# An eight-core encoder trunk: the static order of the first layer's work is laid out with other durations and priorities

## The diff under test

Assumed durations and wished times change. Each score job gets 0.1 us over its columns, each PV 0.13 us; scores are wished 20 us ahead of the exponentials of the step and value products 12.5 us ahead (before: with them, and 1.5 us behind). The tile spans grow from 24(t+1)+12 to 26(t+1)+14 us, attention is wished from 300 us and not 275, and the pieces are set at chosen fractions of the tiles and no longer every 53 us. Six of the input weight blocks and the caches wait for the fourth x block; the history and gate caches load apart, behind the fifth. The output weights wait for the last PV of tile 0, the memory query weights for the second of tile 1. In layer 1 three small transposes are put behind the first products.

```diff
--- before.py
+++ after.py
@@ -205,10 +205,12 @@
 LAST_STEP = {(t, c): g for g, (t, c, b) in enumerate(STEPS)}
 PIECES = [(4096, 64)] + [(p * 256, 256) for p in range(16)]
 LASTP = len(PIECES) - 1
-ATT_AT = 275.0
+ATT_AT = 300.0
 EARLY = (0, SMP, 1)
-SPAN_OF = [24.0 * (t + 1) + 12 for t in range(NTILE)]
+SPAN_OF = [26.0 * (t + 1) + 14 for t in range(NTILE)]
 STARTS = [ATT_AT + sum(SPAN_OF[:t]) for t in range(NTILE + 1)]
+PIECE_IN = [1.4, 2.3, 3.0, 3.5, 4.0, 4.5, 5.0, 5.4, 5.8, 6.2, 6.55, 6.9, 7.2, 7.5, 7.75, 8.02, 8.02]
+piece_at = lambda p: STARTS[int(PIECE_IN[p])] + (PIECE_IN[p] % 1) * SPAN_OF[min(7, int(PIECE_IN[p]))]
 LOC0 = [8, 9, 10, 0, 4, 1, 5, 2, 6, 3, 7]
 
 
@@ -244,10 +246,11 @@
 
     blocks = [6, 7, 8, 9, 10, 11, 12, 1, 2, 0]
     for i, blk in enumerate(blocks):
-        o.add('POOL', ('win0', blk), 0.9, -90 + i, [], mb=0.05 if blk == 6 else 1.05 if blk > 6 else 2.1)
-    o.add('POOL', ('kcs',), 0.9, -70, [], mb=2.1)
-    o.add('POOL', ('vcs',), 3.0, -69, [], mb=2.1)
-    o.add('SP', ('cols',), 1.5, -5, [], mb=0.1)
+        o.add('POOL', ('win0', blk), 0.9, -90 + i, [('xl', 3)] if i > 3 else [], mb=0.05 if blk == 6 else 1.05 if blk > 6 else 2.1)
+    o.add('POOL', ('kcs',), 0.9, -70, [('xl', 3)], mb=2.1)
+    o.add('POOL', ('vcs',), 3.0, -69, [('xl', 3)], mb=2.1)
+    o.add('SP', ('cols',), 3.5, -5, [], mb=0.1)
+    o.add('SP', ('hist',), 7.0, -2, [('xl', 4)], mb=0.1)
     for k in ('colsA', 'colsB'):
         o.add('PE', (k,), 0.3, -20, [('cols',)], banks=[(k,)])
         o.add('ACT', (k + 'e',), 0.4, -20, [(k,)], frees=[(k,)])
@@ -277,7 +280,7 @@
     o.add('ACT', ('fl', t), 0.25, at, [('fe', t)], table='exp')
     o.add('DVE', ('lf', t), 0.2, at, [('fl', t)])
     o.add('SP', ('lfo', t), 0.2, at + 3, [('lf', t)], mb=0.02)
-    o.add('PE', ('cum', t), 0.5, at + 5, [('lf', t), ('cols',)], banks=[('cum', t)])
+    o.add('PE', ('cum', t), 0.5, at + 5, [('lf', t), ('hist',)], banks=[('cum', t)])
     o.add('DVE', ('cm', t), 3.0 if t == SMP else 1.2, at + 5, [('cum', t), ('cm', prev)], frees=[('cum', t)])
 
 
@@ -292,7 +295,7 @@
         o.add('PE', ('h', t, cc), PE_US(8, n), a, x_done(t) + [('win0', 7 + w)], banks=[('h', t, cc)])
         o.add('ACT', ('he', t, cc), ACT_US(n), a + 1.8, [('h', t, cc), ('cgm',) + own], frees=[('h', t, cc)])
         o.add('PE', ('cg', t, cc), PE_US(8, n), a + 1.9, x_done(t) + [('win0', 8 + w)], banks=[('cg', t, cc)])
-        o.add('DVE', ('cgm', t, cc), DVE_US(n) + 0.35, a + 3.7, [('cg', t, cc), ('he', t, cc), ('cgm', prev, cc), ('cvx',) + own], frees=[('cg', t, cc)])
+        o.add('DVE', ('cgm', t, cc), DVE_US(n) + 0.35, a + 3.7, [('hist',)] * (t == SMP) + [('cg', t, cc), ('he', t, cc), ('cgm', prev, cc), ('cvx',) + own], frees=[('cg', t, cc)])
         o.add('ACT', ('ca', t, cc), ACT_US(n), a + 4.5, [('cgm', t, cc), ('bgm',) + own, ('colsBe',)])
         o.add('DVE', ('cvx', t, cc), 2 * DVE_US(n) + 0.1, a + 5.2, [('ca', t, cc)])
         o.add('PE', ('bg', t, cc), PE_US(8, n), a + 4, x_done(t) + [('win0', 9 + w)], banks=[('bg', t, cc)])
@@ -348,29 +351,28 @@
     ends = [('cum', 7), ('cum', SMP), ('so_', 7), ('scat', 7)]
     for t in range(NTILE):
         a = STARTS[t] - 5
-        o.add('DVE', ('bias', t), 0.9, a, [('cm', 7)] + (ends + [('lfo', 7)] * t if t < 2 else [('exp', LAST_STEP[t - 2, 3], 1)]))
+        o.add('DVE', ('bias', t), 0.9, a, [('cm', 7)] + (ends + [('lfo', 7), ('exp', LAST_STEP[0, 2], 1)] * t if t < 2 else [('exp', LAST_STEP[t - 2, 3], 1)]))
         if t:
             o.add('ACT', ('fac', t), 0.25, a, [('bias', t)] + ([('scl', t - 2, 3)] if t > 2 else []), table='exp')
     for g, (t, c, b) in enumerate(STEPS):
-        at = STARTS[t] + SPAN_OF[t] * (c * (4 * t + 4) + b) / (16.0 * t + 16)
+        at = STARTS[t] + SPAN_OF[t] * (c * (4 * t + 4) + b) / (16.0 * t + 16) - 20
         d = b - 4 * t
         n = 512 - max(0, d) * 128
-        pe_t = n / 2400.0 + 0.02
         kt, blk = b // 4, b % 4
-        o.add('PE', ('S', g), pe_t + (0.3 if d >= 0 else 0.0), at, [('qe', t, c), ('kxe', kt, blk)] + ([('bias', t)] if d >= 0 else []) + ([('exp', g - 2, 1)] if g >= 2 else []),
+        o.add('PE', ('S', g), n / 2400.0 + 0.1 + (0.0 if d < 0 else 0.22 if d == 3 else 0.36), at, [('qe', t, c), ('kxe', kt, blk)] + ([('bias', t)] if d >= 0 else []) + ([('exp', g - 2, 1)] if g >= 2 else []),
               banks=[('s', g, 0), ('s', g, 1)])
         for e_ in range(2):
-            o.add('ACT', ('exp', g, e_), ACT_US(n) + 0.06, at, [('S', g), ('bias', t)] + ([('PV', g - 4)] if g >= 4 else ends), frees=[('s', g, e_)], table='exp')
-        o.add('PE', ('PV', g), 2 * pe_t, at + 1.5, [('exp', g, 1), ('exp', g, 0), ('kv', STGIDX['vt', kt, blk])] + ([('PV', g - 1)] if g else []) +
+            o.add('ACT', ('exp', g, e_), ACT_US(n), at + 20, [('S', g), ('bias', t)] + ([('PV', g - 4)] if g >= 4 else ends), frees=[('s', g, e_)], table='exp')
+        o.add('PE', ('PV', g), n / 1200.0 + 0.13, at + 7.5, [('exp', g, 1), ('exp', g, 0), ('kv', STGIDX['vt', kt, blk])] + ([('PV', g - 1)] if g else []) +
               ([('scl', t, c)] if d == 0 and t > 0 else []), banks=[('o', t, c), ('den', t, c)] if b == 0 else [])
         if d == -1:
-            o.add('DVE', ('scl', t, c), 2 * DVE_US(512), at + 1, [('PV', g), ('fac', t)])
+            o.add('DVE', ('scl', t, c), 2 * DVE_US(512), at + 21, [('PV', g), ('fac', t)])
         if d == 3:
             k = 4 * t + c
-            o.add('ACT', ('dln', t, c), ACT_US(512), at + 2, [('PV', g)] + ([('cat',) + divmod(k - 2, 4)] if k >= 2 else []), frees=[('den', t, c)], table='exp')
-            o.add('ACT', ('dex', t, c), ACT_US(512), at + 2, [('dln', t, c)], table='exp')
-            o.add('DVE', ('cat', t, c), DVE_US(512), at + 3, [('dex', t, c)] + ([('cso', k - 2)] if k >= 2 else ends), frees=[('o', t, c)])
-            o.add('SP', ('cso', k), 0.3, at + 8, [('cat', t, c)], mb=0.13)
+            o.add('ACT', ('dln', t, c), ACT_US(512), at + 22, [('PV', g)] + ([('cat',) + divmod(k - 2, 4)] if k >= 2 else []), frees=[('den', t, c)], table='exp')
+            o.add('ACT', ('dex', t, c), ACT_US(512), at + 22, [('dln', t, c)], table='exp')
+            o.add('DVE', ('cat', t, c), DVE_US(512), at + 23, [('dex', t, c)] + ([('cso', k - 2)] if k >= 2 else ends), frees=[('o', t, c)])
+            o.add('SP', ('cso', k), 0.3, at + 28, [('cat', t, c)], mb=0.13)
 
 
 def memory_jobs(o):
@@ -384,8 +386,8 @@
     o.add('POOL', ('mvl', 0), 0.9, at + 2, xd, mb=2.1)
     o.add('POOL', ('kmsl',), 0.9, at + 3, [('cvo', 7, 2), ('cvo', 7, 3)], mb=0.5)
     o.add('POOL', ('mvsl',), 0.9, at + 3, xs, mb=0.5)
-    o.add('POOL', ('wout0',), 1.5, at + 5, cd, mb=4.2)
-    o.add('POOL', ('mq0',), 0.9, at + 6, cd, mb=2.1)
+    o.add('POOL', ('wout0',), 1.5, at + 5, cd + [('PV', LAST_STEP[0, 3])], mb=4.2)
+    o.add('POOL', ('mq0',), 0.9, at + 6, cd + [('PV', LAST_STEP[1, 1])], mb=2.1)
     for mb in range(2):
         o.add('PE', ('memT', mb), 0.6, at + 15, [('mst',)], banks=[('memT', mb)])
         o.add('ACT', ('memTe', mb), ACT_US(1024), at + 15, [('memT', mb)] + cd, frees=[('memT', mb)])
@@ -421,7 +423,7 @@
 
     for p, (c0, n) in enumerate(PIECES):
         t = (p - 1) // 2
-        a = max(ATT_AT + 110 + 53 * p, STARTS[t + 1] + 4) if p else ATT_AT + 110
+        a = piece_at(p)
         if p:
             o.add('SP', ('pc', p), 0.6, a - 12, [('cso', 4 * t + c) for c in range(4)] + [('cvo', t, c) for c in range(4)] + ([('pmq', p - 2, k) for k in range(2)] if p >= 2 else []) + MEM_DONE,
                   mb=0.5)
@@ -430,7 +432,7 @@
         ln0, ln1 = ('P', p, 0), ('P', p, 1)
         pair = lambda k: 2 * PE_US(k, n)
         for j in range(4):
-            in_halves(o, ('pwo', p, j), pair(8), a + 2.5 * j, src + [('wout0',)], ('pr', ln0, j))
+            in_halves(o, ('pwo', p, j), pair(8), a + 2.5 * j, src + [('px', p), ('wout0',)], ('pr', ln0, j))
             o.add('DVE', ('pres', ln0, j), DVE_US(2 * n), a + 2.5 * j + 2, [('pwo', p, j), ('px', p)], frees=[('pr', ln0, j)])
         piece_norm_jobs(o, ln0, n, a + 10)
         for c in range(8):
@@ -608,17 +610,17 @@
     o.add('POOL', ('mo1',), 1.0, base + 12, [('dn', last, 5)], mb=2.1)
     o.add('POOL', ('kms1',), 0.9, base - 35, fin(21), mb=0.5)
     o.add('POOL', ('mvs1',), 0.9, base + 11, [('dn', last, 3)], mb=0.5)
-    o.add('SP', ('gws',), 1.5, base - 39, fin(21), mb=0.5)
+    o.add('SP', ('gws',), 1.5, base - 39, fin(21), mb=4.0)
     o.add('SP', ('bs2l',), 0.3, base - 38, fin(17), mb=0.5)
     o.add('SP', ('bvb',), 0.3, base - 45, fin(19), mb=0.5)
     o.add('SP', ('mk1',), 0.6, base + 11, [('dn', last, 3)], mb=0.5)
     o.add('POOL', ('tril',), 2.5, base - 30, [('gws',)])
     for j in range(2):
-        o.add('PE', ('wsT', j), 0.6, base - 20, [('tril',)], banks=[('wsT', j)])
+        o.add('PE', ('wsT', j), 0.6, base - 20, [('tril',), ('v', 0, 2, 0)], banks=[('wsT', j)])
         o.add('ACT', ('wsTo', j), ACT_US(512), base - 19, [('wsT', j)], frees=[('wsT', j)])
```

(6 more changed lines are left out.)

## What the kernel has to compute

```python
def even_projections(x, w_in, b_f):
    bn, t = x.shape[:2]
    z = x @ w_in
    q, k, v, f, h, bg, cg = jnp.split(z, EVEN_SPLITS, axis=-1)
    hs = (bn, t, FOX_HEADS, FOX_HEAD_DIM)
    logf = jax.nn.log_sigmoid(f.astype(jnp.float32) + b_f.astype(jnp.float32))
    return q.reshape(hs), k.reshape(hs), v.reshape(hs), logf, cg * h, bg
...
        s = jnp.einsum('bqhd,bkhd->bhqk', qb, k, preferred_element_type=jnp.float32) * scale
        s = s + (cq[..., :, None] - c_t[..., None, :])
        qpos = start + jnp.arange(Q_BLOCK)
        s = jnp.where(kpos[None, :] <= qpos[:, None], s, -jnp.inf)
        p = jax.nn.softmax(s, axis=-1)
        return jnp.einsum('bhqk,bkhd->bqhd', p.astype(v.dtype), v)
...
            conv = bg * causal_short_conv(hist, conv_w[e])
            mix_p = jnp.concatenate([att, conv], axis=-1) @ w_out_even[e]
...
        yp = post_norm(yp, mix_p, ln_g[layer, 0], ln_b[layer, 0])
        mk, mv = memory_kv(mem_prompt, mem_w_k[layer], mem_w_v[layer])
        yp = post_norm(yp, memory_attention(yp, mk, mv, mem_w_q[layer], mem_w_o[layer]), ln_g[layer, 1], ln_b[layer, 1])
        yp = post_norm(yp, swiglu(yp, ffn_w_gate[layer], ffn_w_up[layer], ffn_w_down[layer]), ln_g[layer, 2], ln_b[layer, 2])
```

## The kernel as it stood

| what | before |
|---|---|
| time, median of 3 runs (lowest to highest) | 4314.7 us (4307.8 to 4405.2) |
| profiled execution: its time / span of its slowest core | 4314.4 / 4312.8 us |
| busy over the span: TensorE, ScalarE, VectorE, GpSimd | 90%, 48%, 41%, 28% |
| matmuls: products by the common helper L894, FFN down L1202 | 2187.1, 625.0 us |
| matmuls of attention: S L1045, PV L1073 and L1075 | 223.0, 235.2 and 227.1 us |
| ScalarE exponentials L1432 | 678.3 us in 1152 |
| TensorE idle, from 400 to 1500 us (attention) | 139.9 us |
| TensorE idle, 0 to 100 us / 300 to 400 us | 39.8 / 32.2 us |
| mean granted TensorE clock of the eight cores | 0.951 to 0.957 |

### Its profile

The page is one execution under the profiler, slowest core; times in us unless marked ns, Lnnn a source line. Parts: engine busy times, 40 slices in busy tenths (PEclk is TensorE's granted clock), DMA queues, the critical chain, the costliest instruction groups (busy, mean ns, idle before and its releaser), DMA issues.

```text
span 4312.8 us, 71780 instructions; the slowest of 8 cores (4280.3 to 4312.8 us)
## 1 busy us (share of the span) xinstructions
PE 3873.6 (90%) x24982; PEld 2167.2 (50%) x24982; DVE 1773.6 (41%) x2702; ACT 2048.7 (48%) x3712; POOL 1198.8 (28%) x1183
## 2 busy tenths in 40 slices
PE   6996999888887777999999989888787999999998
PEld 3552344444333344666666655444444566666666
DVE  2552355455535433322232226777665222232222
ACT  2434766667666743322232225777775322233223
POOL 2000245454545533000100012554555101100010
PEclk8998999999988988999999999999898999999999
DMA  9667321111133345111112163212238611111110
GB/s 166 181 209 104 96 75 58 60 60 51 60 63 72 54 72 104 52 52 43 40 38 67 34 116 74 74 38 74 73 77 132 108 54 45 38 37 53 52 34 28
DMA packets 312084, 314.10 MB, mean 73 GB/s; under 512 B 25900, under 2 KB 279992, under 8 KB 310200
## 3 DMA queue, kind: packets, MB, share of 16 engines
q1 hardware_dynamic: 178504, 222.58, 16.3%
q0 software_dynamic: 133232, 86.92, 15.9%
HBM read 276.45 MB, written 119.94 MB: 92 GB/s over the span
## 4 chain that ended last, share of the span: by engine, by line
PE 74%; ACT 7%; DMA 7%; DVE 6%; issue 4%; POOL 3%; SPq 0%; DVEq 0%; ACTq 0%; POOLq 0%; another core or an unknown queue 0%
PE ps L894 43%; PE ps L1202 14%; ACT big L1432 4%; PE ps L1279 3%; PE ps L1073 3%; PE ps L1045 2%; PE ps L1075 2%; PE ps L1326 1%; PE ps L1288 1%; DVE big L1883 1%; DMA big<-win 1%; DVE big L1878 1%; DMA big<-fu 1%; DVE big L1931 1%; DMA cv_d<-big 1%
## 5 line engine op out<-in xcount | busy, mean ns | idle before, releaser
L894 PE MATMUL ps<-big 128*128 128x384 bf16 (+5 forms) x13224 | 2187.1, 323 | 98.7 <-DVE big L2016 26.4
L894 PEld LDWEIGHTS ps<-big 128*128 128x128 bf16 x13224 | 1248.9, 99 | 938.7 <-issue 200.4
L1432 ACT ACTIVATE big<-ps,big 128x512 bf16<-128x512 f32 (+3 forms) x1152 | 678.3, 648 | 250.7 <-PE ps L1045 163.2
L1202 PE MATMUL ps<-big 128*128 128x384 bf16 (+1 forms) x3872 | 625.0, 324 | 0.0
L1950 DVE TENSOR_TENSOR big<-ps,big 128x384 bf16<-128x384 f32 (+1 forms) x484 | 263.9, 551 | 828.2 <-PE ps L894 728.3
L1529 ACT ACTIVATE big<-ps 128x384 f32<-128x384 f32 (+1 forms) x484 | 233.1, 483 | 713.5 <-PE ps L894 677.4
L1202 PEld LDWEIGHTS ps<-big 128*128 128x128 bf16 x3872 | 379.4, 98 | 241.8 <-issue 0.5
L1538 ACT ACTIVATE big<-big 128x384 f32<-128x384 f32 (+1 forms) x352 | 172.3, 513 | 657.6 <-DVE big L1911 573.8
L1911 DVE SCALAR_TENSOR_TENSOR big<-big,ps 128x384 f32<-128x384 f32 (+1 forms) x352 | 188.1, 545 | 589.6 <-PE ps L1202 527.4
L2205 POOL TENSOR_TENSOR big<-big 128x384 bf16<-128x384 f32 (+1 forms) x176 | 178.3, 1017 | 791.1 <-DVE big L1911 789.5
L2245 POOL DMA_DIRECT2D big<-x x33 | 30.4, 920 | 1040.4 <-PE ps L894 1019.1
(11 more groups left out here) (223 smaller groups left out, 3574.2 us busy)
## 6 DMA issues: line engine op xcount, KB each, us to landing
big<-x SPq DMA_DIRECT2D x30, 1536.0 KB, 7.3
x<-big SPq DMA_DIRECT2D x20, 1536.0 KB, 6.4
big<-x POOLq DMA_DIRECT2D x30, 768.0 KB, 7.7
big<-xp SPq DMA_DIRECT2D x32, 512.0 KB, 4.8
x_d<-big SPq DMA_DIRECT2D x32, 512.0 KB, 5.4
big<-x_d SPq DMA_DIRECT2D x32, 512.0 KB, 5.5
x<-big SPq DMA_DIRECT2D x16, 1024.0 KB, 5.2
yp<-big SPq DMA_DIRECT2D x64, 256.0 KB, 2.0
```

The lines of the kernel that those rows point to most:

```text
L894: i = mm(out, lhsT=lhs(kc), rhs=rhs(kc), start=(kc == first), stop=(kc == last))
L1202: last = mm(ps[:, 0:n], lhsT=dw(l, m // 2)[:, kc, (m % 2) * 128:(m % 2) * 128 + 128], rhs=HT[:, kc, 0:n], start=(kc == 0), stop=(kc == 21))
L1432: run(out=Pb[g % 4][:, e_, qlo:512], in_=bank(('s', g, e_))[:, qlo:512], func=AF.Exp, bias=biasb[t % 2][:, b, h:h + 1], scale=0.125).then_ ...
```

## A guess before measuring

TensorE's own work was taken to bound the span, with its idle time ahead of the first FFN to win: 32 + 13 + 8 = 53 us, so 4314.7 - 53 = about 4262 us, 8 times in 10 between 4195 and 4325 us.

## On the chip

Faster: a run takes 4.0% less time than it did.

The kernel after took 4136.0 and 4141.9 us, the kernel before 4307.8 and 4314.7 us beside it: a ratio of 0.960 with a 95% interval from 0.9556 to 0.9645, or 172 us less.

What follows compares the result with a forecast made beforehand.

Steps and rivals of the forecast that it cites:

- Scores ahead of value products: In attention: scores laid ahead give ScalarE work earlier; a third of 96.6 us of waits for exponentials, 32 us.
- The fourth x block ahead of the weights: In the front: transposes wait 27.3 us for x behind weights; weights come later in turn, so 13 us gained.
- The output weights held back: In attention's loads: cached memory keys land sooner; 8 us gained of a 12.8 us wait.
- The tail behind attention: Before the first FFN: the last two pieces still follow attention and the 17.3 us wait for x stays; 0 us.
- The danger of a queue of pieces: Behind attention's last step: 60 us unhidden, 20 of gains kept, about 4355 us; slower by over 2% had chance 0.06.

## Afterwards

### Why the prediction was wrong

The prediction was 4262 us with a range from 4195 to 4325 us; the time came out at 4136 to 4142 us, below the range, and the gain was 172 us where 53 were forecast. The direction was right, and the largest term stood for the right part of the change. The step that failed is its size: it was taken as a third of the 96.6 us that TensorE waited for exponentials, 32 us, and four fifths of these waits went, 76 us. The clock, the other waits of attention and the start of layer 1 were not in the sum, and of the two smaller terms one gave nearly nothing and the other less than was booked.

**The main cause.** The change laid scores and value products of attention ahead of the other work in TensorE's fixed order, scores furthest. With that one part put back, and everything else of the change in place, one execution took 4242.9 us against 4136.0 and 4141.9: 104 of the 172 us hang on it. Done alone on the kernel before it gave a ratio of 0.982 to that kernel (0.9772 to 0.9864). It works in two ways. Scores run further ahead, so that ScalarE has exponentials to do while TensorE does other products; and attention's work goes ahead of projections and pieces whenever it is ready. With only the second, the kernel took a ratio of 0.974, with only the first 0.972, with neither about 0.985 (one execution), with both 0.960. The rest of the change, done without this part, is smaller: the loads and the start of layer 1 alone gave about 0.992 (one execution).

**Scores ahead of value products: the right mechanism, mis-sized.** The waits for exponentials fell from 96.6 to 20.2 us, so 76 us of them went, not the forecast third of 32. The forecast gave no reason for the third. It also took these waits as the whole of what the order costs: from the first to the last exponential attention shrank by 162 us (1205.3 to 1042.9 on the slowest cores, 1191 to 1038 on the mean of the eight), and TensorE's idle time up to the first FFN by 107.6 us. TensorE's waits for VectorE in attention, added up, went from 48.2 to 29.7 us along with the waits for exponentials. The Trainium skill says in "PSUM — Partial Sum Buffer", section "Engine vs sequencer instructions", that matmuls start and complete in program order. The trace agrees: at 1003.99 us of the kernel before ScalarE was through with its exponentials, the next scores stood behind products in TensorE's order, and ScalarE was idle for 4.09 us.

**The clock: missing from the sum.** The forecast read a granted clock of 0.91 and 0.90 in attention and priced nothing for it. Up to the first FFN the same matmuls took 1415.0 us of busy time before and 1372.4 after: 42.6 us less, with the clock going from 0.92 to 0.95 (busy time times clock is 1302 and 1304 us, so the clock accounts for it). Among the kernels that were run, busy time falls as idle time falls: 276.6 us idle with 1415.0 busy, 240.3 with 1402.4 (the whole change with scores and value products put back), 219.9 with 1390.0 (scores and value products alone), 169.0 with 1372.4 (after). The exception is the kernel with only the loads and layer 1 changed: 255.7 us idle, and 1415.8 busy as in the kernel before. The windows of the kernel with scores and value products put back show both levels in one place (us of the stretch; busy us and instructions of TensorE, its weight loads, VectorE, ScalarE and GpSimd; then clock, DMA share, GB/s):

```profile
1097.00:1103.00 6.00, 4.55 (x34) 2.02 (x32) 0.00 (x0) 4.34 (x8) 0.00 (x0) 1.00 1.25 192
1103.00:1109.00 6.00, 5.07 (x22) 2.32 (x23) 0.69 (x1) 2.27 (x4) 0.00 (x0) 0.53 1.27 148
1109.00:1115.00 6.00, 6.00 (x45) 3.00 (x44) 1.38 (x2) 2.32 (x5) 0.00 (x0) 0.90 1.03 135
```

TensorE was busy for 4.55 of the first 6 us. Then, in the second stretch, the clock stood at 0.53, near the lower level of 1.2 GHz, and its matmuls came at 22 in 5.07 us of busy time where the third has 45 in 6.00. Its timeline shows the gap that the clock fell behind, and what the same pair of scores costs on either side of it:

```profile
1100.61 0.39 PE L1047 MATMUL ps<-big 64*128 64x512 bf16 x2
...
1103.93 0.61 PE L1047 MATMUL ps<-big 64*128 64x512 bf16 x2 [2.38 <-DVE big L1864]
```

0.61 us in place of 0.39, behind 2.38 us of waiting for VectorE. The Trainium skill says in "TensorE: Matmul & The Clock Gate", section "What's actually happening", that the default is throttled and activity releases the throttle. The rows above agree: 0.53 behind the gap, 0.90 in the third stretch, with TensorE busy all through it. That the idle time caused the lower clock is read from these rows and from the four kernels named; no run changed the gaps alone.

**The fourth x block ahead of the weights: nearly nothing.** The forecast gave it 13 us of a wait of 27.3 us. The wait for x fell to 13.6 us, but the wait for weights rose from 2.3 to 16.4 us in the same stretch, and TensorE's idle time ahead of the first exponential went from 51.6 to 50.4 us. Over the eight cores the two waits together went from 29.4 to 27.2 us on the mean: 2 us, not 13. The prediction had said that the weights would come later in turn, and had the DMA share of 1.02 in hand; what failed is that it still booked a gain. The Trainium skill says in "DMA: Bandwidth & Descriptors", section "Issuing engines are not separate DMA queues", that transfers started by different engines run on the same 16 DMA engines and interleave. The trace agrees: the share is 1.02 before and 1.03 after, 172 GB/s in both, so most of what x gained the weights lost.

**The output weights held back: the mechanism right, the gain smaller than booked.** 8 of 12.8 us were forecast for the wait for the cached memory keys, since they would land sooner. They did: on the eight cores in 21.1 to 24.6 us before and in 3.9 to 5.8 after. On the slowest core the wait went from 12.8 to 0.3 us, but that is luck of the core: over the eight cores the wait was 7.0 us on the mean before (0 to 12.8) and 4.8 after (0.3 to 9.5). The wait hangs also on when TensorE gets to the transposes of the keys. With scores and value products put back and the output weights still held back, the load started at 351.4 us and landed in 4.0, but TensorE stood there already and waited for 11.7 us (10.6 on the mean of the eight cores).

**The tile spans and the places of the pieces: not in the sum.** The forecast named the spread of the pieces only as a danger, and gave it no gain. With the old tile spans and piece times put back, one execution took 4180.3 us: about 41 us. How much of the rest is due to the new assumed durations was not tried.

**The start of layer 1: missing from the sum.** The diff put three small transposes behind the first products of layer 1. Before, TensorE stood for 16.4 us at the first of them, until GpSimd had masked the mixing matrices, and GpSimd had itself waited 23.9 us for their load:

```profile
PE ps L1231 <- POOL big L2308: 16.4, 1, 16.4
```

After, that wait isn't there, and from the first FFN to the end the kernel takes 22 us less (2621.2 to 2599.0). With only the loads and layer 1 changed that part took 2597.2 us, with only scores and value products changed 2625.1, so the 22 us belong here; 16.4 of them have this wait's name. The wait was in the trace, and the forecast looked only ahead of the first FFN.

**The tail behind attention: as forecast.** 0 was forecast, and the stage from the last exponential to the first FFN went from 152.4 to 153.3 us. The danger of a queue of pieces there, which would have cost 60 us, did not come: the stage does more matmuls (794 for 691) in the same time.

### What to carry to other kernels

Where two engines feed each other and neither is full, read the order of the one that has filling work: how many steps of the producer stand ahead of each consumer, and what stands between them. When you price such a change, look at all the idle time of the stage and at the clock, not only at the one wait that carries the name of the cause: here the named wait was 96.6 us, 76 of it went, and the time up to the first FFN fell by 150. Read a wait of a few us on all the cores before you book it: one core showed 12.8 us and the mean of the eight was 7.0. And a lead of the producer and a priority of the pair over filling work are two levers; here each gave about half, so try both.

### What the runs showed of the hardware

- Up to the first FFN the same matmuls took 1415.0 us of busy time with 276.6 us of idle time and a granted clock of 0.92, and 1372.4 us with 169.0 us of idle time and 0.95.
- Behind a gap of 2.38 us a stretch of 6 us had a clock of 0.53, and the same pair of score products took 0.61 us and not 0.39.
- A load of the cached memory keys landed in 21.1 to 24.6 us in the kernel before, with the load of the output weights behind it, and in 3.9 to 5.8 us with that load held back.
- The waits for x and for weights in the first 100 us differ among the cores of one execution of the same kernel: before, 17.0 us for x and 10.9 for weights on core 0, 27.6 and 6.2 on core 7; their sum moves less than their parts. A single core's wait of 20.4 us for one block (10.8 to 21.3 on the eight cores) was no safe ground for a term.
